# Gate and value products of two attentions with the weights standing still and h moving

## The diff under test

In the second attention the gate weights (48 columns of each block) stand still, and h moves in 256 columns; that runs inside the roped product after chunk 13, ScalarE copies the 48x256 sum, and two transposes after the last chunk put tokens on partitions. In the third attention the value weights become chunk 1 of the roped product, copied to `TURN` and transposed after chunk 2. The first scores of the third attention wait for all ropes but two, all later ones for all ropes, where the first waited for all.

```diff
@@ -189,7 +189,7 @@
 
 
 ROPES2 = ([(m, "r", 0) for m in (0, 1, *range(4, 12))] + [(m, "k", par) for m in range(12, 16) for par in range(2)])
-ROPES3 = [(0, "k", 0), (0, "k", 1)] + [(m, "r", 0) for m in range(1, 9)]
+ROPES3 = [(0, "k", 0), (0, "k", 1)] + [(m, "r", 0) for m in range(2, 10)]
 
 A_WIN = 21760
 A_Q = 3072
@@ -204,6 +204,7 @@
 A_SQ = 24576
 A_HIDV = A_SQ + D
 A_GATE = 12608
+A_TURN = 18944
 A_T1, A_T2 = 19456, 19712
 A_VCC = 19968
 A_KCC = A_VCC + D
@@ -395,6 +396,7 @@
         Z = A(A_Z, 2, 4, T)
         WIN = A(A_WIN, 2, 16, 60)
         VV = A(A_VV, TT, 512)
+        TURN = A(A_TURN, T)
         KCC = A(A_KCC, 4, 2, N_CMP)
         VCC = A(A_VCC, 4, 2, P)
         HIDV = A(A_HIDV, 8, 4, 32)
@@ -442,7 +444,7 @@
 
         OUTS = {}
         n_out = 0
-        for name, n in [("qk1", 18), ("wq", 16), ("u", NKEYS), ("nsa", 16), ("up2", 32), ("swa", 9), ("up3", 32)]:
+        for name, n in [("qk1", 18), ("wq", 16), ("u", NKEYS), ("nsa", 16), ("up2", 32), ("swa", 10), ("up3", 32)]:
             OUTS[name] = n_out
             n_out += n
         ROPE2, ROPE3 = len(ROPES2), len(ROPES3)
@@ -779,6 +781,8 @@
                 w = width(s)
                 if n >= 2:
                     pe.wait_ge(S["exp_done"], n - 1)
+                if kind == "swa":
+                    pe.wait_ge(S["rope_done"], ROPE2 + ROPE3 - (2 if n == att3[0]["n"] else 0))
                 if kind == "cmp":
                     pe.wait_ge(S["cmp_taken"], 6)
                 if kind == "dsa" and g == 2:
@@ -1054,13 +1058,15 @@
                         m = pe.matmul(banks[:, u % 4, T:2 * T], rot, x, start=True, stop=True)
                     m.then_inc(S["rotated"], 1)
 
-            def roped_product(name, n, units, u0, norm):
+            def roped_product(name, n, units, u0, norm, beside={}):
                 by = {}
                 for i, u in enumerate(units):
                     by.setdefault(u[0], []).append((i, u))
                 def between(m):
                     for i, u in by.get(m - 1, []):
                         rope([u], u0 + i, OUTS[name], 0)
+                    if m in beside:
+                        beside[m]()
                 product(name, n, h_rhs, lambda k: h_ready(norm, k), between)
                 for m in (n - 1,):
                     for i, u in by.get(m, []):
@@ -1109,7 +1115,12 @@
             norm_transpose(2, lambda: ada_columns([A(A_ACC2[v], D) for v in (6, 7)], 5))
             ada_columns([A(A_ACC2[11], D)], 6)
             pe.wait_ge(S["rope_loaded"], 16)
-            roped_product("nsa", 16, ROPES2, 0, 2)
+            def narrow_gates():
+                pe.wait_ge(S["narrow_split"], 2)
+                for k in range(DB):
+                    m = passes(banks[0:48, 4, 0:T], (WGH[:, k, :], WGL[:, k, :]), h_rhs(k), k == 0, k == DB - 1)
+                m.then_inc(S["gate_products"], 1)
+            roped_product("nsa", 16, ROPES2, 0, 2, beside={13: narrow_gates})
 
             def half_sum(hf):
                 for b in range(4 * hf, 4 * hf + 4):
@@ -1118,12 +1129,9 @@
                                   skip_group_check=True)
                 if hf:
                     m.then_inc(S["ada_summed"], 1)
+            pe.wait_ge(S["gate_turning"], 1)
             for t in range(TT):
-                if t == 0:
-                    pe.wait_ge(S["narrow_split"], 2)
-                for k in range(DB):
-                    m = passes(banks[:, 4, t * P:t * P + 48], h_tile(k, t), (WGH[:, k, :], WGL[:, k, :]),
-                               k == 0, k == DB - 1)
+                m = pe.transpose(banks[:, 5, t * P:t * P + 48], TURN[0:48, tile[t]], ident[0:48, 0:48])
             m.then_inc(S["gate_ready"], 1)
             pe.wait_ge(S["out_taken"], OUTS["nsa"] + 16)
             deep("nsa_v", 4, 512, per=2, bank=6)
@@ -1194,13 +1202,12 @@
             mlp("2", 3)
             norm_transpose(4, lambda: summed_3(ADA_BEFORE["mlp2"] + 4 * DB, (14, 17), 9))
             keep_busy(6, 13 - SUM_BANK[9])
-            roped_product("swa", 9, ROPES3, ROPE2, 4)
-            w = arrived_split(chunk["swa"] + 9)
-            for t in range(TT):
-                for k in range(DB):
-                    m = passes(banks[:, 4, t * P:(t + 1) * P], h_tile(k, t), columns_of(w, k * P, P), k == 0, k == DB - 1)
-            m.then_inc(S["chunk_used"], 1)
-            pe.wait_ge(S["rope_done"], ROPE2 + ROPE3)
+            def turn_values():
+                pe.wait_ge(S["out_taken"], OUTS["swa"] + 2)
+                for t in range(TT):
+                    m = pe.transpose(banks[:, 4, t * P:(t + 1) * P], TURN[:, tile[t]], ident)
+                m.then_inc(S["values_turned"], 1)
+            roped_product("swa", 10, ROPES3, ROPE2, 4, beside={2: turn_values})
             pe.wait_ge(S["vv_taken"], 3)
             attention(att3, lambda s, h: KD[:, h // 8, :], lambda s, h: Q2[:, h // 2, :],
                       lambda s, h, kt: VV[:, kt, (h // 8) * HD:(h // 8 + 1) * HD])
@@ -1560,6 +1567,9 @@
                     if m >= 3 and m - 3 in last_unit:
                         act.wait_ge(S["rope_done"], last_unit[m - 3] + 1)
                 act.activation(dst, banks[:, 6 + o % 2, 0:T], ACT.Copy, scale=scale).then_inc(S["out_taken"], 1)
+                if m == 14:
+                    act.wait_ge(S["gate_products"], 1)
+                    act.activation(TURN[0:48, :], banks[0:48, 4, 0:T], ACT.Copy).then_inc(S["gate_turning"], 1)
                 if m == 5:
 
                     act.wait_ge(S["rope_done"], 2)
@@ -1572,7 +1582,7 @@
                                     .then_inc(S[f"z_loaded{kv}"], 16)
 
             act.wait_ge(S["gate_ready"], 1)
-            act.activation(GATE, banks[:, 4, 0:T].rearrange("p (t c) -> p t c", t=2)[:, :, 0:48], ACT.Exp, scale=-1.0)\
+            act.activation(GATE, banks[:, 5, 0:T].rearrange("p (t c) -> p t c", t=2)[:, :, 0:48], ACT.Exp, scale=-1.0)\
                 .then_inc(S["gate_taken"], 1)
             for c in range(4):
                 used(chunk["nsa_v"] + c)
@@ -1640,16 +1650,17 @@
             last_unit = {}
             for i, (raw, kind, par) in enumerate(ROPES3):
                 last_unit[raw] = ROPE2 + i
-            for m in range(9):
+            for m in range(10):
                 used(chunk["swa"] + m)
                 o = OUTS["swa"] + m
-                if m >= 3:
+                if m >= 3 and m - 3 in last_unit:
                     act.wait_ge(S["rope_done"], last_unit[m - 3] + 1)
-                act.activation(RAW[:, m % 3, :], banks[:, 6 + o % 2, 0:T], ACT.Copy, scale=0.125 if m else 1.0)\
+                act.activation(TURN if m == 1 else RAW[:, m % 3, :], banks[:, 6 + o % 2, 0:T], ACT.Copy, scale=0.125 if m > 1 else 1.0)\
                     .then_inc(S["out_taken"], 1)
-            used(chunk["swa"] + 9)
-            act.activation(VV[:, :, 0:P], banks[:, 4, 0:T].rearrange("p (t c) -> p t c", t=2), ACT.Copy)\
-                .then_inc(S["vv_taken"], 1)
+                if m == 3:
+                    act.wait_ge(S["values_turned"], 1)
+                    act.activation(VV[:, :, 0:P], banks[:, 4, 0:T].rearrange("p (t c) -> p t c", t=2), ACT.Copy)\
+                        .then_inc(S["vv_taken"], 1)
             attention(att3)
             act.wait_ge(S["branch_gate_ready"], 4)
             used_deep("out3", (4, 2), (5, 3))
@@ -2318,7 +2329,7 @@
         w["nsa_phi_w1_2"][0].reshape(2, 4, 4, P, 256).transpose(1, 0, 3, 2, 4).reshape(8, P, D),
         w["nsa_w_out_2"][0].reshape(DB, P, D),
         up_and_down(w["mlp_w_up_2"][0], w["mlp_w_down_2"][0]),
-        blocks(columns(si, (1024, 1152), (0, 1024), (1152, 1280))),
+        blocks(columns(si, (1024, 1152), (1152, 1280), (0, 1024))),
         w["swa_w_out_2"][0].reshape(DB, P, D),
         up_and_down(w["mlp_w_up_2"][1], w["mlp_w_down_2"][1]),
     ])
```

## The program it belongs to

```python
def nsa_mixer(h, w_in, w_out, ...):            # second attention
    proj = h @ w_in                            # 1024 -> 2608; the last 48 columns are g
    q, kc, vc, ks, vs, kw, vw, g = jnp.split(proj, splits, axis=-1)
    q, kc, ks, kw = (apply_rope(t, cos, sin) for t in (q, kc, ks, kw))
    ...                                        # compressed, selected and banded attention
    g = jax.nn.sigmoid(g.astype(jnp.float32)).astype(h.dtype)
    g = g.reshape(B, S, NSA_KV_HEADS, NSA_GROUP, 3)
    o = g[..., 0:1] * o_cmp + g[..., 1:2] * o_sel + g[..., 2:3] * o_win
    return o.reshape(B, S, qd) @ w_out

def swa_sink_mixer(h, w_in, w_out, sinks, cos, sin):   # third attention
    q, k, v = jnp.split(h @ w_in, [qd, qd + kd], axis=-1)   # 1024, 128 and 128 columns
    q, k = apply_rope(q, cos, sin), apply_rope(k, cos, sin)
    o = banded_attention(q, k, v, SWA_WINDOW, sinks)
    return o.reshape(B, S, qd) @ w_out
```

## Baseline

| | us |
|---|---|
| median of 3 runs | 1744.11 (1742.55 to 1745.33) |
| profiled execution | 1745.61 |
| its span | 1743.5 |
| TensorE matmul busy | 1682.9 (97%) |
| VectorE busy | 1233.0 (71%) |
| ScalarE busy | 914.9 (52%) |
| GpSimd busy | 513.3 (29%) |
| share of TensorE in the chain that ended last | 86% |
| mean granted clock of TensorE | 0.979 |

### Its profile

One profiled execution on the slowest core, in us unless ns is written; L12 is line 12 of the kernel. 1 busy time (PEld: TensorE's weight loads), 2 busy tenths in 40 slices (PEclk: granted clock), 3 DMA queues, 4 the chain that ended last, 5 costly groups with the idle time before them and its releaser, 6 DMA issues.

```text
span 1743.5 us, 31922 instructions
## 1 busy us (share of the span) xinstructions
PE 1682.9 (97%) x11049; PEld 1487.4 (85%) x11054; DVE 1233.0 (71%) x2231; ACT 914.9 (52%) x1751; POOL 513.3 (29%) x207
## 2 busy tenths in 40 slices
PE   6998999999999999999999999998999999899998
PEld 3976899999999998788888879965799998589997
DVE  4367759689719893877777758846788878656666
ACT  3454544455469994455555554258644445564443
POOL 0960128989975555000000005500200005020000
PEclk8999999999999999999999998999999999999999
DMA  8865655555553334988778655340477764045553
GB/s 334 303 228 182 254 184 184 184 181 182 181 169 119 112 111 162 333 289 289 289 289 289 217 181 158 109 165 1 147 270 283 283 211 138 20 129 186 189 184 108
DMA packets 98424, 341.11 MB, mean 196 GB/s; under 512 B 12147, under 2 KB 16003, under 8 KB 98340
## 3 DMA queue, kind: packets, MB, share of 16 engines
q1 hardware_dynamic: 93988, 336.01, 56.7%
q10 hardware_dynamic: 4352, 4.02, 0.8%
HBM read 337.87 MB, written 1.07 MB: 194 GB/s over the span
## 4 chain that ended last, share of the span: by engine, by line
PE 86%; DVE 5%; ACT 4%; DMA 2%; issue 2%; ACTq 0%; SPq 0%; DVEq 0%
PE banks L642 25%; PE banks L643 24%; PE banks L644 24%; PE banks L981 3%; PE banks L826 1%; DMA ada_ring<-in_ada 1%; PE banks L793 1%; DVE arena L1675 1%; ACT arena L1314 1%; PE banks L842 1%; DMA arena<-in_ada 1%; PE banks L887 1%; ACT weights_high L1272 1%; DVE arena L1786 1%; PE banks L773 1%
## 5 line engine op out<-in xcount | busy, mean ns | idle before, releaser
L598 POOL TENSOR_TENSOR weights_low<-ring,weights_high 128x1024 fp32r<-128x1024 f32 x202 | 512.1, 2549 | 1025.3 <-DVE ht_low L1750 584.0
L1272 ACT ACTIVATE weights_high<-ring 128x1024 fp32r<-128x1024 f32 x480 | 505.7, 1054 | 481.7 <-PE banks L644 474.8
L642 PE MATMUL banks<-ht_high,weights_high 128*128 128x256 f32 x2008 | 580.2, 289 | 3.9 <-DVE ht_low L1750 3.6
L643 PE MATMUL banks<-ht_low,weights_high 128*128 128x256 f32 x2008 | 569.6, 284 | 0.0
L644 PE MATMUL banks<-ht_high,weights_low 128*128 128x256 f32 x2008 | 569.5, 284 | 0.0
L642 PEld LDWEIGHTS banks<-ht_high,weights_high 128*128 128x128 f32 x2008 | 386.6, 193 | 10.2 <-issue 5.8
L643 PEld LDWEIGHTS banks<-ht_low,weights_high 128*128 128x128 f32 x2008 | 386.8, 193 | 2.7
L644 PEld LDWEIGHTS banks<-ht_high,weights_low 128*128 128x128 f32 x2008 | 386.3, 192 | 0.0
L1730 DVE TENSOR_TENSOR weights_low<-ring,weights_high 128x1024 fp32r<-128x1024 f32 x278 | 339.6, 1223 | 44.0 <-ACT weights_high L1272 38.3
L642 PE MATMUL banks<-weights_high,ga_parts 128*128 128x512 f32 x504 | 197.7, 392 | 5.4 <-DVE ga_parts L2050 5.2
L643 PE MATMUL banks<-weights_low,ga_parts 128*128 128x512 f32 x504 | 196.8, 391 | 0.0
(11 more groups left out here) (288 smaller groups left out, 2293.2 us busy)
## 6 DMA issues: line engine op xcount, KB each, us to landing
ring<-in_stream SPq DMA_DIRECT2D x490, 512.0 KB, 3.6
arena<-in_ada SPq DMA_DIRECT2D x88, 512.0 KB, 4.8
ada_ring<-in_ada SPq DMA_DIRECT2D x56, 512.0 KB, 4.3
arena<-bias_rows ACTq DMA_DIRECT2D x1, 2048.0 KB, 20.6
X<-in_x SPq DMA_DIRECT2D x1, 1024.0 KB, 5.9
out<-X SPq DMA_DIRECT2D x4, 256.0 KB, 2.0
arena<-arena ACTq DMA_DIRECT2D x8, 127.5 KB, 3.3
arena<-in_norm_final SPq DMA_DIRECT2D x1, 512.0 KB, 4.6
```

Source lines behind the costliest of these rows:

```text
L598: pool.tensor_tensor(WL[:, c % SLOTS, :], ring[:, c % SLOTS, :], WH[:, c % HIGHS, :], ALU.subtract)\
L642: pe.matmul(out, wh, xh, start=start, stop=False, **kw)
L643: pe.matmul(out, wh, xl, start=False, stop=False, **kw)
L1272: act.activation(WH[:, c % HIGHS, :], ring[:, c % SLOTS, :], ACT.Copy).then_inc(S["high_ready"], 1)
```

## Measured

The edit hardly moved the run time (-0.34%).

| | before | after |
|---|---|---|
| median, us (7 runs each) | 1744.07 (1741.18 to 1746.28) | 1737.85 (1735.06 to 1738.42) |
| ratio | | 0.9966 (0.9954 to 0.9977) |
| profiled execution, us | 1745.61 | 1737.93 |
| its span, us | 1743.5 | 1736.1 |

The medians lie 6.2 us apart; the ratio says 0.34% faster, and its interval 4.0 to 8.0 us. The top of the page of the changed kernel (busy us, share of the span, instructions): TensorE executes 39 matmuls fewer in the records and is busy 7.9 us less, VectorE and ScalarE are within 1 us of what they were.

The account below looks back on a forecast made before the run. TensorE, one chain of matmul passes, was taken to bound the kernel where the change acts. Gains of 3.3 + 2.1 + 2.5 = 7.9 us, less a little for an overlooked wait, gave 1736.8 us, range 1733.5 to 1741.0.

Parts of the forecast that it names:

- The gate passes: Second attention, gate products: 48 passes taking 6.6 us become 24 passes (2.9 us) and two transposes (0.4 us), removing 3.3 us.
- The clock at the gates: Second attention: the fall to about half clock goes with the narrow stream; its 4.4 us on the value products give 2.1 us.
- The values: Third attention: value products moved into the roped product, second scores some 2 to 3 us earlier, gain 2.5 us.
- work off its backlog: Third attention: VectorE, one unit behind in its ropes, catches up during the value chunk, which has no rope.
- the forecast 1487.5: Third attention: the estimated end of VectorE's last rope, about 1487.5 us.
- an unlikely way to the other side: Half clock through the third attention after waiting for ropes, and in the second's value products: all given back, 1745 us; slower 0.02.
- something overlooked: Whole kernel: a little taken off the 7.9 us sum for a wait not foreseen.

## Looking back

### Why the prediction was right, and where one of its terms was wrong

Forecast was 1736.8 us, 7.3 us faster; measured were 1737.85 us, 6.2 faster. The main cause of the outcome is the turned form of the gate products in the second attention: 24 passes with 256 columns of h moving instead of 48 passes with 48 columns, at nearly the same price for each pass, and without the fall of TensorE's clock that the narrow stream brings.

**The gate passes: the total right, its parts not.** Gate products that took 6.6 us were to become 24 passes and two transposes of 3.3 us together. The turned passes took 3.0 us, the transposes put another 0.5 us between the last rotation and the first value product (0.78 us instead of 0.25), and that product came 3.2 us sooner. With the gates alone turned the kernel was 3.7 us faster (1.2 to 6.1). But the prediction booked the 3.3 us as the price of passes, at 0.12 us each, and 48 passes at that price make 5.8 us, not 6.6. With the clock full the 48 narrow passes take 5.25 us, measured where they were moved in their old form into the roped product; in their old place they took 6.58 because the clock fell 4.3 us into them. So fewer passes gave 1.9 us, and 1.3 us of this term belong to the clock. The narrow passes followed each other at 0.11 us with 48 columns moving, and the third attention's old value products at the same 0.11 with 128 columns moving, where passes with 256 columns take 0.12: the load of the still 128x128 operand sets the pace of the narrow ones. The Trainium skill, "TensorE: Matmul & The Clock Gate", section "LDWEIGHTS (loading the stationary operand)", puts a load at its columns divided by 1.2 GHz, which for 128 columns is an estimate of 0.107 us; the spacing of 0.11 us agrees.

**The clock at the gates: right.** The fall to half, 6.8 us long, from the midst of the narrow passes into the value products, was taken to go with the narrow stream, and to be worth 2.1 us behind it. It showed in the profile of the kernel before and in that with only the values turned, and in none of the four with the gates turned; the value products shrank from 13.19 to 11.10 us at a clock of 1.00 instead of 0.83. With the old form moved to the new place the clock fell all the same, at 1112.0, right at the end of the 48 passes, and the kernel was no faster than before by more than the noise (ratio 0.9997, 0.9987 to 1.0006). Form, not place, makes the gain. In the profiles the clock is the larger part of it: 3.4 us of the 5.3 by which the first scores come sooner.

**What the second attention kept.** From a common mark ahead of the gates the first scores of the second attention came 5.3 us sooner. The way from there to its output projection took 83.78 us before, 84.10 in the changed kernel, and 85.74 with the gates alone turned. Over it the clock was at half for 13.6 us before, 13.6 in the changed kernel and 17.0 with the gates alone. So in its profile the changed kernel gave back 0.3 us, and the one with the gates alone 2.0, of which the 3.4 us more at half explain 1.7. The prediction had no term for this; one profile of each does not show how much of it lies in the medians.

**The values: wrong.** Taking the value products into the roped product of the third attention was to bring 2.5 us. With the values alone turned the kernel was 0.3 us faster, between 2.1 faster and 1.2 slower. The step that failed is the tail of the ropes and what it leaves of the head start. The first scores did start 3.5 us sooner. The second scores, which wait for the last two ropes, were to start 2 to 3 us sooner and the kernel to keep all of it; they started 1.6 us sooner. The prediction was right that VectorE would work off its backlog, but not about what follows from it. Every sum of a rope that runs beside GpSimd's subtraction for the weights takes 2.35 to 2.40 us instead of 0.42. Before, the backlog had put the last two sums into a pause of 5.06 us in GpSimd's work; without the backlog the sum before the last ran beside the last subtraction. So the last rope ended at 1480.82 in a kernel that was 7.1 us ahead at that point, 1488.0 on the clock of the kernel before instead of the forecast 1487.5, and TensorE waited 2.18 us for it. With that one subtraction moved to VectorE behind the attention, the sum took 0.42 us and the wait 0.43, and the second scores kept 3.4 us of the 3.5. What was left was not safe either: the clock was named only as an unlikely way to the other side, and in the changed kernel's profile it was at half for 13.6 us, which made the third attention 37.21 us long instead of 33.83 and left 0.15 us of the head start. With fillers in the two waits of TensorE it took 32.91 us at full clock; with the subtraction moved it took 31.26. In the kernel with only the values turned the clock was no worse than before, the attention was 2.0 us longer by the wait, and 1.5 us were left. So the wait is there in all three profiles with turned values, the subtraction in its place and no fillers (2.17 to 2.18 us), and the clock's share differs from one to the next.

**The sum: in range, with one term too large.** 5.4 us at the gates and 2.5 at the values were added to 7.9 and cut to 7.3 for something overlooked. Measured each by itself the gates gave 3.7 us and the values 0.3, and the whole change gave 6.2; the intervals of the gates (1.2 to 6.1) and of the whole (4.0 to 8.0) overlap, so no part of it has to be unexplained. Whether the halves help each other stays open: in the profiles the clock's stretches differ from kernel to kernel by as much. That the total came within 1.1 us of the forecast is in part luck. The range, 1733.5 to 1741.0, was wide enough to hold a kernel that gained nothing at the values.

### What to carry to other kernels

Where a product has few output columns and many tokens, let the narrow operand stand still and move the wide one: with a pass at 0.11 to 0.12 us either way, the number of passes is the price (1.9 us here, after 0.5 for the transposes, whose copy hid behind another chunk). Look at the granted clock as well: with 48 columns moving it fell in all three profiles that had the stream, which cost 3.4 us in the kernel before, and with 128 columns moving, in the value products, it did not fall during them. Price the passes at full clock and the clock by itself, or it is counted in both. When work is taken from the tail of a stage, look at which engine's queue now ends last and at what runs beside it; here the wait for VectorE's last two ropes, one of them slowed by GpSimd, took back 1.9 us of 3.5.

### What the runs showed of the hardware

- TensorE's granted clock fell to 1.2 GHz, half of 2.4, while its record was 100% busy: 5.25 of 5.25 us with 48 columns moving, then 3.4 us at half over a chunk that moved 256 columns, then full again. The Trainium skill, "TensorE: Matmul & The Clock Gate", section "What's actually happening", says that a monitor sets the clock by how busy the array has recently been; here a record that was busy throughout did not keep it up. In the two profiles with that stream in its old place the stretch at half was 6.8 us long and began during the stream. 48 passes with 128 columns moving, at the same spacing of 0.11 us, ran at full clock (5.66 us).
- A VectorE sum of two 128x256 tensors in SBUF took 0.42 us alone and 2.35 to 2.40 us beside a GpSimd subtraction of 2.35 to 2.40 us (six sums before, six after), and each ended 0.28 to 0.29 us after the subtraction did. In the one case, with only the values turned, where it began 0.09 us behind the subtraction instead of 0.28 it took 2.58 us and still ended 0.28 after it: the sum waits for the subtraction's end. The operation ahead of it in the same rope, which reads PSUM and ran into the start of the subtraction (1476.68 to 1477.10, from 1476.86 beside it), took 0.42 us. Moving the subtraction to VectorE behind the attention gave the 0.42 back.
- The same third attention took 37.21 us at a mean clock of 0.82 and, with fillers in its waits, 32.91 us at 1.00, with TensorE recorded busy for only 28.8 us of the first. A stage bound by the chain over three engines still pays for TensorE's clock, since its links include short matmuls: the second scores took 2.08 us at half clock and 1.14 at full.
